# Routing a mixture-of-experts block tile by tile during the output projection, with the token table built by one-hot products

### What does this kernel compute?

```python
o = jnp.concatenate([o_gla.reshape(B, S, ...), o_att.reshape(B, S, ...)], axis=-1)
x = x + gate1 * rms_norm(o @ w_out, g_post_mix)
h = rms_norm(x, g_pre_ffn) * (1.0 + scale2) + shift2          # 1024 tokens x 1024
# moe_ffn(h)
logits = h @ w_router + b_router                              # 32 experts
top_v, top_i = lax.top_k(logits, 4); gates = softmax(top_v)
e_flat = top_i.reshape(A); counts = jnp.bincount(e_flat, length=32)
padded = (counts + 127) // 128 * 128
pad_end = cumsum(padded); pad_start = pad_end - padded
dest = pad_start[e_sorted] + arange(A) - start[e_sorted]
row_tok = zeros(R).at[dest].set(tok_flat[order])              # which token sits in which row
block_expert = minimum(searchsorted(pad_end, arange(n_blocks) * 128, side='right'), 31)
xs = h[row_tok].reshape(n_blocks, 128, D)
gu = xb @ w_gate_up[e] + b_gate_up[e]                         # for each block xb of expert e
gate, up = split(gu); gate = minimum(gate, 7); up = clip(up, -7, 7)
y = ((up + 1) * gate * sigmoid(1.702 * gate)) @ w_down[e] + b_down[e]
out = zeros.at[row_tok].add(y * row_gate)
x = x + gate2 * rms_norm(out, g_post_ffn)
```

### What was edited?

The tables of routing move to `route`, at the place of the last 4096 columns of `Q`, where the loop keeps the blocks' rows and activations. Each tile's top 4, its place within its expert (`counts`, `place_rows`) and its gates (`gate_rows`) are done two tiles behind the projection. Token numbers reach the block table by `table`: four products of a one-hot row matrix scaled by the token number and a one-hot column matrix, accumulated in one PSUM bank over all tiles. The table stays on the chip and a block's indices are one column of it, copied by GpSimd; no DMA reads or writes it. The slots for the gather at the end are worked out by GpSimd after the second gather. Pieces 0 to 3 of the first expert are loaded during the projection, pieces 8 to 23 after the first gather has landed. `high` waits for the biases at piece 12. In the tail, `XR` and `YR` exchange places and `XR` is loaded when piece 7 of the last block has been used.

```diff
-        YR = W[:, 0:16384].rearrange("p (r n) -> p r n", r=16)
+        YR = W[:, 8192:24576].rearrange("p (r n) -> p r n", r=16)
...
-        XR = W[:, 16384:24576].rearrange("p (t d) -> p t d", t=NT)
+        XR = W[:, 0:8192].rearrange("p (t d) -> p t d", t=NT)
...
             sp.wait_ge(gl_o, 32)
             sp.dma_start(wout_sb[:, :, :], w_out[0].rearrange("(k p) n -> p k n", p=P)).then_inc(wout_in, 16)
-            sp.wait_ge(const_done, 1)
-            sp.dma_start(tok_dram.rearrange("(p b) a -> p (b a)", p=P), ZI[:, :]).then_inc(zero_st, 16)
             sp.wait_ge(at_or, 4 * NT)
...
                 sp.dma_start(X1[:, 4 * b:4 * b + 4, :], x[0, b * 512:(b + 1) * 512, :].rearrange("(t p) d -> p t d", p=P)).then_inc(x_again[b], 16)
-            for t in range(NT):
-                sp.wait_ge(h2_row, t + 1)
-                sp.dma_start(h2_dram[t * P:(t + 1) * P, :], xn2[:, t % 2, :]).then_inc(h2_st[t % 2], 16)
-                sp.dma_start(x1_dram[t * P:(t + 1) * P, :], X1[:, t, :]).then_inc(x1_st, 16)
+            def store_rows():
+                for t in range(NT):
+                    sp.wait_ge(h2_row, t + 1)
+                    sp.dma_start(h2_dram[t * P:(t + 1) * P, :], xn2[:, t % 2, :]).then_inc(h2_st[t % 2], 16)
+                    sp.dma_start(x1_dram[t * P:(t + 1) * P, :], X1[:, t, :]).then_inc(x1_st, 16)
...
                 if before is None:
-                    sp.wait_ge(h2_row, NT)
-                    sp.wait_ge(x1_st, 16 * NT)
-                    for g in (2, 3, 1):
-                        gate_up(g)
+                    sp.wait_ge(og_Tr, NT)
+                    gate_up(0)
+                    store_rows()
+                    gate_up(1)
                     sp.wait_ge(y_ps, NT)
                     biases()
+                    sp.wait_ge(x1_st, 16 * NT)
+                    sp.wait_ge(xg_in, 16)
+                    for g in range(2, 4):
+                        gate_up(g)
                     for g in range(2):
                         down(g)
-                    sp.wait_ge(gmt_r, 1)
-                    gate_up(0)
                     return
...
-            sp.wait_ge(lo_done, total * NS + nth(NS - 1))
+            sp.wait_ge(lo_done, total * NS + nth(7))
             for b in range(2):
                 sp.dma_start(XR[:, 4 * b:4 * b + 4, :], x1_dram[b * 512:(b + 1) * 512, :].rearrange("(t p) d -> p t d", p=P)).then_inc(x_again[b], 16)
             sp.wait_ge(ring_used, total * NS + nth(-1))
-            sp.dma_start(bdn[:, :], b_down[0]).then_inc(bdn_in, 16)
+            sp.dma_start(bdn[:, :], b_down[0]).then_inc(rows_in, 16)
...
-            pl.wait_ge(slots_ready, 1)
...
-            pl.wait_ge(tok_st, 16 * NT * TOPK)
             for b in range(2):
                 pl.wait_ge(h2_st[b], 16 * NT // 2)
-            pl.wait_ge(plan_ready, 1)
-            total = pl.value_load(CEI[0:1, NE:NE + 1], min_val=1, max_val=MAXB)
-            last = pl.value_load(CEI[0:1, NE + 1:NE + 2], min_val=NE - 1, max_val=MAXB - 1)
-            def gather(i, n):
+            pl.wait_ge(ixt_ready, 1)
+            def gather(n, i=None):
                 pl.wait_ge(held_done, n if i is None else i + n)
-                if i is not None:
...
-                pl.wait_ge(ix_in, n * 16 if i is None else i * 16 + n * 16)
                 hold()
                 pl.indirect_dma_start(XG, None, h2_dram, bass.IndirectOffsetOnAxis(ap=IX[:, 0:1], axis=0)).then_inc(xg_in, 16)
+            def column(n, i=None):
+                if i is None:
+                    c = pl.value_load(CBI[0:1, n - 1:n], min_val=0, max_val=NE * NT - 1)
+                    pl.wait_ge(tx_ps, n - 1)
+                else:
+                    c = pl.value_load(CBI[0:1, bass.ds(i + (n - 1), 1)], min_val=0, max_val=NE * NT - 1)
+                    pl.wait_ge(tx_ps, i + (n - 1))
+                pl.wait_ge(xg_in, (n - 1) * 16 if i is None else i * 16 + (n - 1) * 16)
+                pl.tensor_copy(IX[:, :], IXT[:, bass.ds(c, 1)]).then_inc(ix_col, 1)
+                pl.wait_ge(ix_col, n if i is None else i + n)
...
+            pl.tensor_copy(IX[:, :], IXT[:, 0:1]).then_inc(ix_col, 1)
+            pl.wait_ge(ix_col, 1)
+            gather(1)
+            pl.wait_ge(plan_ready, 1)
+            total = pl.value_load(CEI[0:1, NE:NE + 1], min_val=1, max_val=MAXB)
+            last = pl.value_load(CEI[0:1, NE + 1:NE + 2], min_val=NE - 1, max_val=MAXB - 1)
+            column(2)
+            gather(2)
+            pl.wait_ge(gmt_ps, 1)
+            link(pl.tensor_scalar(cn[:, 3, :], cn[:, 3, :], float(BLK), None, ALU.mult))
+            link(pl.tensor_tensor(SM, OH[:, :, :, :].rearrange("p t k e -> p (t k) e"), cn[:, 3, :].unsqueeze(1).broadcast_to([P, NT * TOPK, NE]), ALU.mult))
+            for half in (16, 8, 4, 2, 1):
+                link(pl.tensor_tensor(SM[:, :, 0:half], SM[:, :, 0:half], SM[:, :, half:2 * half], ALU.add))
+            link(pl.tensor_tensor(SL[:, :, :].rearrange("p t k -> p (t k)"), SM[:, :, 0], pos[:, :, :].rearrange("p t k -> p (t k)"), ALU.add))
+            link(pl.tensor_copy(SLI[:, :], SL[:, :, :].rearrange("p t k -> p (t k)")))
+            pl.nop().then_inc(sl_ready, 1)
             with pl.Fori(1, last) as i:
-                gather(i, 2)
+                column(2, i)
+                gather(2, i)
...
+            def counts(t):
+                pe.wait_ge(mk_ready, t + 1)
+                if t:
+                    pe.matmul(PS[:, 6, 64:96], ones[:, :], MS[:, t - 1, :], start=True, stop=False)
+                pe.matmul(PS[:, 6, 64:96], tri[:, :], MK[:, t, :], start=(t == 0), stop=True).then_inc(po_ps, 1)
+            def table(t):
+                pe.wait_ge(tab_ready, t + 1)
+                for k in range(TOPK):
+                    m = pe.matmul(PS[:, 7, 0:256], rowh[:, t % 2, k, :], colh[:, t % 2, k, :],
+                                  start=(t == 0 and k == 0), stop=(t == NT - 1 and k == TOPK - 1))
+                m.then_inc(tab_ps, 1)
+            for t in range(NT):
+                if t >= 2:
                     pe.wait_ge(x1_ready, t - 1)
-                if t < NT:
...
-                    m.then_inc(y_ps, 1)
+                for k in range(KD):
+                    for s in range(2):
+                        m = pe.matmul(PS[:, 2 * (t % 2) + s, :], OT[:, k, t * P:(t + 1) * P], wout_sb[:, k, s * 512:(s + 1) * 512],
+                                      start=(k == 0), stop=(k == KD - 1))
+                    if t >= 2 and k == 2:
+                        logits(t - 2)
+                    if t >= 2 and k == 5:
+                        counts(t - 2)
+                m.then_inc(y_ps, 1)
+                if t >= 1:
+                    h2_transposed(t - 1)
                 if t >= 2:
-                    logits(t - 2)
...
-            pe.wait_ge(gmt_r, 1)
+                    table(t - 2)
+            logits(NT - 2)
+            counts(NT - 2)
+            h2_transposed(NT - 1)
+            logits(NT - 1)
+            table(NT - 2)
+            counts(NT - 1)
+            pe.matmul(PS[:, 0, 0:NE], ones[:, :], MS[:, NT - 1, :], start=True, stop=True).then_inc(po_ps, 1)
+            table(NT - 1)
+            pe.wait_ge(eb_ready, 1)
+            for j in range(2):
+                m = pe.matmul(PS[0:1, 1, j * MAXB:(j + 1) * MAXB], EB[:, j:j + 1], ident[0:MAXB, 0:MAXB], start=True, stop=True)
+            m.then_inc(po_ps, 1)
...
             pe.wait_ge(xg_in, 16)
             x_T()
+            pe.wait_ge(gates_ready, NT)
+            for t in range(NT):
+                m = tr(PS[0:NE, 2 + t // 4, (t % 4) * P:(t % 4 + 1) * P], GM[:, t, :])
+            m.then_inc(gmt_ps, 1)
+            pe.wait_ge(plan_ready, 1)
+            last = pe.value_load(CEI[0:1, NE + 1:NE + 2], min_val=NE - 1, max_val=MAXB - 1)
...
+            def early_high(s):
+                if s == 0:
+                    a.wait_ge(w_piece[0], 32)
+                a.activation(hi[place(s)], raw[:, s, :], ACT.Copy).then_inc(hi_done, 1 + (AHEAD if s == AHEAD - 1 else 0))
+            def gates(t):
+                a.wait_ge(g_in8, t + 1)
+                a.activation(GT8[:, t, :], GT8[:, t, :], ACT.Exp).then_inc(g_exp, 1)
+            for t in range(NT):
+                if t >= 2:
+                    gates(t - 2)
                 a.wait_ge(y_ps, t + 1)
                 link(a.activation(SQ[:, :].rearrange("p (a n) -> p a n", a=2), PS[:, 2 * (t % 2):2 * (t % 2) + 2, :], ACT.Square,
                                   accum_out=st[:, 16 + t:17 + t]))
                 a.nop().then_inc(y_ssq, 1)
+                if t:
+                    h2_out(t - 1)
                 a.wait_ge(x1_ready, t + 1)
                 link(a.activation(SQ[:, :], X1[:, t, :], ACT.Square, accum_out=st[:, 24 + t:25 + t]))
                 a.nop().then_inc(x1_ssq, 1)
-                if t:
-                    h2_out(t - 1)
+            gates(NT - 2)
             h2_out(NT - 1)
-            a.wait_ge(g_exp, 1)
```

(141 more changed lines are left out.)

77 lines of the change are left out of this document (11 added, 66 removed).

### What did one profiled run look like?

How to read it: one execution, slowest core, us unless ns; L and a number is a source line. 1 busy time by engine, 2 the same in 40 slices (tenths; PEclk the granted TensorE clock), 3 DMA queues, 4 the chain that set the end, 5 groups by cost and what they waited for, 6 DMA issues and landing times.

```text
span 2842.8 us, 36585 instructions
## 1 busy us (share of the span) xinstructions
PE 2535.8 (89%) x11438; PEld 1921.8 (68%) x11438; DVE 2321.4 (82%) x2630; ACT 1775.8 (62%) x2207; POOL 288.1 (10%) x383
## 2 busy tenths in 40 slices
PE   3999777889817999999999999999999999999977
PEld 2477544554516778787878887788877888777762
DVE  6533466872436999999999999999999999999975
ACT  2123321552115777878878887788887888877761
POOL 2000000000050000101000100011000000000006
PEclk8999755899958999999999999999999999999998
DMA  7515000103175969191596296600497366999967
GB/s 282 227 60 233 19 1 1 60 9 119 74 222 214 396 245 368 69 364 49 204 392 230 80 344 235 253 31 31 173 372 304 145 224 223 373 395 395 395 245 299
DMA packets 234030, 593.80 MB, mean 209 GB/s; under 512 B 15792, under 2 KB 17116, under 8 KB 230780
## 3 DMA queue, kind: packets, MB, share of 16 engines
q1 hardware_dynamic: 211712, 521.83, 49.5%
q0 software_dynamic: 22272, 71.36, 6.7%
HBM read 536.46 MB, written 56.69 MB: 209 GB/s over the span
## 4 chain that ended last, share of the span: by engine, by line
PE 30%; DVE 25%; issue 16%; DMA 12%; ACT 11%; POOL 3%; ACTq 1%; SPq 1%; DVEq 0%; POOLq 0%
DVE Q L1584 11%; DMA R<-in_b_gate_up_dram 10%; PE PS L900 9%; ACT Q L1175 6%; PE PS L698 6%; DVE more_ring L1584 4%; PE PS L869 4%; DVE R L1606 3%; PE PS L624 2%; PE PS L679 2%; ACT more_ring L1175 2%; DVE Q L1601 1%; ACT R L1195 1%; POOL slot_token L564 1%; PE PS L750 1%
## 5 line engine op out<-in xcount | busy, mean ns | idle before, releaser
L900 PE MATMUL PS<-Q 128*128 128x512 f32 x4992 | 1213.5, 396 | 7.4 <-DVE Q L1584 4.6
L900 PEld LDWEIGHTS PS<-Q 128*128 128x128 f32 x4992 | 934.1, 190 | 202.1 <-DVE Q L1584 7.3
L1584 DVE TENSOR_TENSOR Q<-W,Q 128x1024 fp32r<-128x1024 f32 x832 | 977.0, 1219 | 70.0 <-ACT Q L1175 70.0
L1175 ACT ACTIVATE Q<-W 128x1024 fp32r<-128x1024 f32 x832 | 828.2, 1049 | 110.2 <-DMA R<-in_b_gate_up_dram 53.2
L900 PE MATMUL PS<-more_ring,Q 128*128 128x512 f32 x2496 | 606.0, 392 | 2.6 <-DVE Q L1601 2.6
L900 PEld LDWEIGHTS PS<-more_ring,Q 128*128 128x128 f32 x2496 | 465.1, 188 | 115.4 <-issue 17.1
L1584 DVE TENSOR_TENSOR more_ring<-W,more_ring 128x1024 fp32r<-128x1024 f32 x416 | 498.2, 1218 | 0.6 <-ACT more_ring L1175 0.5
L1175 ACT ACTIVATE more_ring<-W 128x1024 fp32r<-128x1024 f32 x416 | 426.8, 1052 | 35.5 <-PE PS L900 34.3
L624 PE MATMUL PS<-ident,R 128*128 128x128 f32 x960 | 146.5, 291 | 113.3 <-DMA R<-h_rows,IX 50.1
L624 PEld LDWEIGHTS PS<-ident,R 128*128 128x128 f32 x960 | 118.8, 149 | 152.8 <-issue 77.9
L698 PE MATMUL PS<-Q 128*128 128x512 f32 (+1 forms) x768 | 158.7, 368 | 9.8 <-DVE Q L1303 9.0
(11 more groups left out here) (206 smaller groups left out, 2024.1 us busy)
## 6 DMA issues: line engine op xcount, KB each, us to landing
W<-in_w_gate_up_dram SPq DMA_DIRECT2D x256, 1024.0 KB, 12.2
W<-in_w_down_dram SPq DMA_DIRECT2D x64, 2048.0 KB, 9.4
R<-in_b_gate_up_dram SPq DMA_DIRECT2D x64, 512.0 KB, 14.3
expert_rows<-R POOLq DMA_DIRECT2D x52, 512.0 KB, 6.6
W<-in_w_ada_dram SPq DMA_DIRECT2D x24, 1024.0 KB, 7.5
expert_rows<-W SPq DMA_DIRECT2D x4, 4096.0 KB, 30.2
W<-in_w_in_dram SPq DMA_DIRECT2D x4, 2048.0 KB, 8.8
W<-in_x_dram SPq DMA_DIRECT2D x3, 2048.0 KB, 12.9
```

The source lines that it names most:

```text
L900: m = pe.matmul(PS[:, 2 * h + a, :], rows[:, k, :], piece[place(s)][:, a * 512:(a + 1) * 512], start=(k == 0 and step == 0), stop=(k == KD ...
L1175: a.activation(hi[place(s)], raw[:, s % NS, :], ACT.Copy).then_inc(hi_done, 1 + skip)
L1584: v.tensor_tensor(lo[place(s)], raw[:, s % NS, :], hi[place(s)].bitcast(F32), ALU.subtract).then_inc(lo_done, 1 + skip)
```

### How fast was the old version?

| what | value |
|---|---|
| median of 3 runs | 2844.18 us |
| the profiled execution, its own time | 2844.38 us |
| its span in the trace | 2842.8 us |
| TensorE (PE) busy | 2535.8 us, 89% |
| VectorE (DVE) busy | 2321.4 us, 82% |
| ScalarE (ACT) busy | 1775.8 us, 62% |
| GpSimd (POOL) busy | 288.1 us, 10% |
| DMA | 593.80 MB, mean 209 GB/s |
| ScalarE's copy of the transposed block, L1181 | 52 times, first at 865.8 us, last at 2710.6 us |
| ScalarE idle before L1175 (`high`) with the bias load as the releaser | 53.2 us |
| share of the chain that ended last, DMA into `R` from the biases | 10% |

### Faster or slower?

Change in run time: -3.3%.

The changed kernel takes 2751.81 us (median of 4 runs, 2748.34 to 2754.52) against 2843.84 us before (4 runs): ratio 0.967, 95% interval 0.966 to 0.968. That is 92 us less; 69 had been forecast. The profiled execution spans 2746.7 us, 96.1 less than the 2842.8 of before. Two marks split this: TensorE's first expert product, and ScalarE's copy of a block's transposed rows, which happens once for each of the 52 blocks.

The account below looks back on a forecast made before the run. The prediction took serial routing, where TensorE mostly waits, late biases in the expert loop and the tail's late store as the recoverable time. 44 + 20 + 5 = 69 us gave 2775 us, between 2752 and 2802.

Parts of the forecast that it names:

- 44 us net from the routing: Between last router product and first expert product: 52 us come off the 80 us wait, less 8 us added to the projection.
- What stays behind the last router product: Routing stretch: one tile's remaining routing, first gather with transposes and first splits, estimated at 28 us from neighbouring short operations.
- What TensorE pays in the projection: Projection, paced by TensorE: count and table products add about 1.3 us for each of six tiles, 8 us.
- 20 of the loop's 42 us: Expert loop: later bias wait recovers 20 of 42 us above the 35.34 us pace; 1.9 us per block where DMA is half idle.
- the full DMA queues: Expert loop: in a run of new experts DMA is full at 395 GB/s, so only the first two or three blocks gain.
- 5 us in the tail: Kernel's end: last store lands 8.61 us late beside 4 MB of residual rows; loading these early gives 5 us.
- the warnings against the sum: Possible losses: first blocks a few microseconds; VectorE work, GpSimd's slots (20 us) and full DMA queues could end near 2860 us; slower 0.03.
- The other warnings: VectorE's added 6 us a tile holds up projected tiles; GpSimd's slot arithmetic delays the first block by 20 us.

### Why the prediction missed

Time was forecast to come from three places: 44 us net from the routing, 20 us from the expert loop and 5 us from the tail. It did come from these three, but each was sized too small; together they put 2775 us where 2751.81 was measured, just under the low end of the range (2752). Most of the 23 us missing are in the routing (13) and the loop (10).

**The main cause of the gain is the end of the serial routing stretch.** With the change the first expert product comes at 811.1 us instead of 868.1, 57 us earlier, out of 96 in the traces. It takes several things together, as kernels that had only part of them showed. What each of them gained at the first product is counted from the start of the projection with `w_out`, because the stages ahead of it differ by over 4 us between executions. The old kernel without its 32 scatters to memory reached the product 37.5 us earlier (the kernel took 2808.0 us). That is less than the 53.7 us from the scatters' start to the index read, for three reasons that its trace shows: the plan of the blocks still ended behind the scatters' start, which left 46.5 us; the index read and the gather took 11.7 us instead of 7.1; and the first splits now waited for the load of the first four weight pieces, which put the product 8.9 us behind the rows instead of 4.4. With these pieces loaded first as well, 42.7 us were gained, and with the whole change 56.9. But the changed kernel with the per-tile work done after the projection gained only 27.0 (2781.2 us in all): the one-hot table done late is slower than the old plan would be without scatters, and only its place beside the projection, worth 29.9 us, makes it pay.

**Step "44 us net from the routing": mis-sized, 57 measured.** It had two terms. What stays behind the last router product was put at 28 us, one sum over one tile's top 4, counting, placing and table product, the first gather and the first splits; it measured 20.3 (790.80 to 811.10). Of these, 8.9 go until the table is in SBUF, 1.3 to the gather's issue, 4.4 to the rows, 3.1 to the transposes and ScalarE's copy, 1.4 to VectorE being late and 1.3 to its part of the rows. So the first splits are nearly off the path: VectorE's four (805.26 to 809.91) run beside the transposes and the copy and stand out by only those 1.4 us. Counted in full behind the rows they would explain 3.3 of the 7.7 us too many, an estimate from these 4.65 and 1.4 us. As the 28 us were given without their parts, it stays open which of the others were sized too long. What TensorE pays in the projection was put at 8 us. The kernel without interleaving shows that the interleaved work costs 4.8; that kernel's last router product comes in turn 1.9 us sooner than the old kernel's, counted in the same way. There the seventh tile's router product no longer stands between the last tile's row and its transposes, though that tile's top 4 now stands in front of the row. The net is 2.9 us. So 5.1 of the 13 us missing in the term come from the projection, 7.7 from the shorter tail of the routing.

**Step "20 of the loop's 42 us": mis-sized, 29.8 measured, and the wait's place shown as its cause.** With the wait for the biases back at piece 8 the changed kernel's loop took 1846.2 us, and the old kernel with the wait at piece 12 alone took 1812.4 us instead of 1844.8, so the move is worth 31 us in the one and 32 in the other. The step priced each waited block at 1.9 us, from two neighbouring blocks in a run of new experts (37.20 us apart against 35.34). The first block of such a run lost more: 8 intervals of 37.9 to 38.9 us, 2.9 us over the pace; why it is the first was not isolated. The move frees these blocks (35.3 to 35.8 us at the same places), and eight times 2.9 us make 23 of the 29.8. Two neighbouring bias loads in the chain of waits were a poor sample of all. That the full DMA queues would keep the pace slow later in a run of new experts agrees with the traces. Late in the loop, where new experts follow each other, the intervals after the change are still 37.10 us, and ScalarE waits for the biases at piece 12 as well. Windows and ScalarE's timeline after the change:

```profile
2550.00:2587.00 37.00, 34.89 (x161) 28.38 (x160) 35.17 (x36) 29.36 (x32) 2.48 (x5) 1.00 1.04 396
```
```profile
2571.30 2.01 ACT L1228 ACTIVATE more_ring<-W 128x1024 fp32r<-128x1024 f32 x2 [2.16 <-DMA R<-in_b_gate_up_dram]
```

The DMA share is 1.04 and the rate 396 GB/s. 51 intervals of 35.34 are 1802.3 us, so 12.7 us of waits are left of 42. The Trainium skill, "HBM Reference", section "Specifications (TRN2)", gives about 425 GB/s for a core that streams alone; this trace held 395 to 396 over whole blocks, which mix weight pieces with bias broadcasts, gathers and stores, and the measurement decides here.

**Step "5 us in the tail": mis-sized, 7.9 measured in the traces.** The last store's wait fell from 8.61 to 3.88 us, 4.7 us, as forecast. With the residual rows' load put back to the end alone, the wait was 8.35 us again and the tail 7.4 us longer. The other 3 us came after the gathers had begun, while the 4 MB would still have been landing; which gather or row gave them was not isolated.

**Of the warnings against the sum, one came true in size.** It had been said that the first blocks might lose a few microseconds to pieces loaded later. It agrees with the traces, though no run put this load back alone: from the first block's copy to the fifth block's store the changed kernel took 200.0 us, and the old kernel with the wait for the biases at piece 12 took 195.3. In the changed kernel ScalarE waited for the biases four times in that stretch (0.94, 2.14, 0.81 and 2.15 us), in the other twice (0.64 and 2.22 us), and the DMA share in the first 37 us was 1.04 against 0.66. Over the whole loop 2.5 us of this remained (1815.0 against 1812.4). It is hidden in a comparison with the kernel before, whose wait at piece 8 cost about as much in the same blocks (199.3). The other warnings did not come true. GpSimd's slot arithmetic ends at 817.66 us, and ScalarE, which waits for it before the loop, was still in the pieces ahead of it at 821.38, so it cost nothing. VectorE's per-tile work did not hold up the projected tiles, whose spacing on TensorE went only from 16.34 to 17.31 us, and to 16.40 without the interleaved work.

**What stays open.** The profiled spans differ by 96.1 us, the medians by 92.0; the changed kernel's four runs lie 6.2 us apart, so that shares of a few microseconds are told by the traces, not by the medians, and each kernel has one trace.

### What carries over to other kernels?

When one chain ends a wait, look for the next one that ends just before it: here the plan of the blocks and a weight load stood behind the scatters, and freeing one without the others gives part of the gap. Work that takes 5.0 us a tile when it stands alone behind the projection cost 4.8 us for seven tiles together beside it; in this change the place mattered more than the method. And a wait for data that are needed later should sit at the last piece where it is still safe: one line moved by four pieces was worth a third of this change. Where the DMA engines were full (share 1.04) it gave only part of the wait back.

### What did the runs show of the hardware?

- Most scatters of 128 single words took GpSimd 1.26 us each (0.96 and 0.30 to the next), all 32 of them 45 us, and beside them a 2 MB load of weights took 19.0 us instead of 9.0.
- Short VectorE operations of the plan (128x32) took 0.18 to 0.24 us and the next one began 0.03 to 0.04 us after its end, even where each waits for the one before; the plan's 19 steps from 799.05 to 803.96 us so took 4.9 us. Width costs less than the count of steps: the comparisons of 128x256, eight times as wide, took 0.35 us.
